# A four-run encoder trunk: half of the second sequence's input projection moved into the first one's head groups, and the last output projection into another run's FFN

## What was changed

1. The norm of run 1's input and run 1's token-major projection come early. The norm runs in gaps of run 0's token-major projection. The 28 token tiles are cut in halves of 12 matmuls, 56 pieces, and from the first step of run 0's linear attention on, each piece stands ahead of one head-group step, on all engines. They are evacuated to spare memory: tokA_early lies where the FFN's temporaries are, the others where run 1's x was. After run 0's gather, ACT issues four SBUF to SBUF copies (tokA, gv, gg, co) and copies vaug. Run 1's rope loads wait for the copies; its tables, head squares and rotations stand between run 0's output adds and in the feature tiles. Stage n = 0 now goes: output projection, feature-major half, FFN.
2. Run 3's output projection stands in run 2's FFN, at the start of pair 8 of 11, in banks 4 to 7, with its norm: sums in pair 8, spread in pair 9, scaled rows on DVE and ACT at the start of pair 10. The FFN of run 3 then follows the last down tiles of run 2. tokA and the temporaries of that norm share memory.
3. In runs 2 and 3 the FFN norm, head squares and rotations are placed anew in the projection (`between`); rotations stand in the feature tiles.
4. Steps: linear attention yields four times instead of three before ktil's transposes, mLSTM seven times instead of four before those of ri, gather three times before it starts. ACT's and DVE's mLSTM streams are cut into more steps.
5. SP stores x nine units behind the last down unit of the run.
6. Waits that compared with counts within a run now count over all runs (g and v banks, act, down tiles).

Cut to its core:

```diff
 def weight_units():
-    units = [(0, "in", u) for u in range(N_IN)]
+    units = [(0, "in", u) for u in range(N_IN)] + [(1, "in", u) for u in range(N_TOK)]
     for n in range(N_RUN):
         late = [(n - 1, "d", FT - 2), (n - 1, "d", FT - 1)] if n else []
-        units += [(n, "out", 0), (n, "out", 1)] + late + [(n, "out", o) for o in range(2, KT)]
+        out = [(n, "out", o) for o in range(KT)]
+        units += out[:2] + late + out[2:] if n < N_RUN - 1 else late
         if n + 1 < N_RUN:
-            units += [(n + 1, "in", u) for u in range(N_IN)]
+            units += [(n + 1, "in", u) for u in range(0 if n else N_TOK, N_IN)]
         for j in range(0, FT, 2):
+            if n == N_RUN - 2 and j == 2 * EARLY_OUT:
+                units += [(n + 1, "out", o) for o in range(KT)]
...
         def _(sp):
...
+            stores = {PLACE[n, "d", FT - 1] + RAW + SPLIT + 2: n for n in range(N_RUN - 1)}
             for u in range(3, len(UNITS)):
                 load_unit(u)
-                n, kind, i = UNITS[u]
-                if kind == "out" and i == 3 and n >= 1:
-                    store_x(n - 1)
+                if u in stores:
+                    store_x(stores[u])
...
         def _(pe):
...
+            def project_tokens(n):
...
+                            if k == KT // 2 - 1:
+                                yield
                         mm.then_inc(in_psum, 1)
+                        yield
...
             def feed_forward(n):
...
                 for pair in range(NP):
+                    if n == N_RUN - 2 and pair == EARLY_OUT:
+                        for o in range(KT):
+                            project_out(n + 1, o)
                     yield from up(n, "g", 2 * pair)
                     yield from up(n, "v", 2 * pair)
                     if pair:
                         yield from down(n, pair - 1)
+                    if n == N_RUN - 2 and pair == EARLY_OUT:
+                        sum_squares(norm_ffn(n + 1))
+                    elif n == N_RUN - 2 and pair == EARLY_OUT + 1:
+                        spread(norm_ffn(n + 1))
...
-                    yield
-                    yield
-                    yield
+                    for _ in range(4):
+                        yield
                     for ht in range(2):
                         pe.wait_ge(gx_used, 4 * b1 + 2)
...
-                for _ in range(4):
+                for _ in range(7):
                     yield
                 pe.wait_ge(rc_ready, n + 1)
...
             def gather(n):
+                for _ in range(3):
+                    yield
                 pe.wait_ge(ml_done, n + 1)
...
-            project_in(0, lambda e: None)
-            for _ in head_groups(0):
+            for p, _ in enumerate(project_tokens(0)):
+                if p == 2 * 8:
+                    sum_squares(norm_in(1))
+                elif p == 2 * 11:
+                    spread(norm_in(1))
+            for _ in project_features(0):
+                pass
+            others = head_groups(0)
+            for _ in range(ATT_PLACES):
+                next(others)
+            for _ in project_tokens(1):
+                next(others)
+            for _ in others:
                 pass
...
+                if n == 0:
+                    for f, _ in enumerate(project_features(1)):
+                        if f == 2:
+                            sum_squares(m)
+                        elif f == 4:
+                            spread(m)
...
         def _(act):
...
             def gather(n):
...
+                if n == 0:
+                    act.wait_ge(act_evac, E_ACT + E_TOK // 2)
+                    act.wait_ge(dve_evac, E_DVE + E_TOK // 2)
+                    for dst, src in ((tokA, tokA_early), (gv, gv_early), (gg, gg_early), (co, co_early)):
+                        act.dma_start(dst[:], src[:]).then_inc(moved, 16)
+                    act.activation(vaug[:, :, :, 0:HD], vaug_early[:], ACT.Copy).then_inc(vaug_moved, 1)
...
+                if n == 0:
+                    split_after(n, "out", 4)
+                    load_rope(1)
+                    split_after(n, "out", 5)
+                    qk_roots(1)
...
         def _(dve):
...
             def feed_forward(n):
...
+                    if n == N_RUN - 2 and pair == EARLY_OUT:
+                        for o in range(KT):
+                            add_out(n + 1, o)
+                            add_square(early_out, o)
+                    elif n == N_RUN - 2 and pair == EARLY_OUT + 2:
+                        for k in range(KT + 1):
+                            scale_rows(early_out, 1 - s, vec[:, l, V_FFN:V_FFN + KT], k)
...
+                if n == 0:
+                    for o in range(2, KT):
+                        add_out(n, o)
+                        if o == 3:
+                            rotary_tables(1)
+                            for tt in range(SB):
+                                head_squares(1, tt)
+                            dve.sem_inc(qk_sums, 1)
+                        elif o == 5:
+                            head_rms(1)
+                        if o >= 5:
+                            rotate(1, o - 5)
...
+                if n == 0:
+                    for k in range(KT):
+                        add_square(m, k)
+                    for f, _ in enumerate(project_features(1)):
+                        if f == 1:
+                            diagonal(m)
+                            for k in range(KT + 1):
+                                scale_rows(m, s, gain, k)
+                        elif f == 5:
+                            rotate(1, SB - 1)
```

More of the change, by code:

```diff
@@ L429, in project_out @@
                 pe.wait_ge(lo_ready, u + 1)
+                first = 4 if n == N_RUN - 1 else 0
                 if o == 0:
@@ new lines, in project_features, with between @@
+            def project_features(n):
+                for e in range(E_TOK, E_ALL):
+                    if e == E_TOK:
+                        split_after(n, "in", N_TOK - 1)
+                    if e % 2 == 0:
+                        evacuate(n, e)
+                        split_after(n, "in", N_TOK + e - E_TOK)
+                    yield
+            def between(n, m, s, p):
+                start = 2 if n else 6
+                e = (p - start) // 4 * 2
+                if p < start or (p - start) % 4:
+                    return
+                if e == 0:
+                    for k in range(KT):
+                        square(m, s, k)
+                elif e == 4:
+                    load_rope(n)
+                elif e == 6:
+                    roots(m)
+                elif e in (10, 12, 14, 16):
+                    high(m, s, e - 10)
+                    high(m, s, e - 9)
+                elif e == 24:
+                    qk_roots(n)
@@ L912, in feed_forward @@
                     yield
+                    if n == N_RUN - 2 and pair == EARLY_OUT:
+                        roots(early_out)
                     init_g(j + 1)
@@ L1155, in _ @@
             split_until(SPLIT)
-            project_in(0, lambda e: None)
-            for _ in head_groups(0):
+            act.wait_ge(x1_loaded, 16)
+            for p, _ in enumerate(project_tokens(0)):
+                between(0, norm_in(1), 1, p)
+            for _ in project_features(0):
+                pass
+            others = head_groups(0)
+            for _ in range(ATT_PLACES):
+                next(others)
+            act.wait_ge(h_ready, (norm_in(1) + 1) * KT)
+            for _ in project_tokens(1):
+                next(others)
+            for _ in others:
                 pass
@@ L1375, in feed_forward @@
                     yield
+                    if n == N_RUN - 2 and pair == EARLY_OUT:
+                        diagonal(early_out)
                     conv_g(j + 1)
@@ L1704, in _ @@
                 scale_rows(0, 0, vec[:, 0, V_MIX:V_MIX + KT], k)
-            project_in(0, lambda e: None)
-            for _ in head_groups(0):
+            for p, _ in enumerate(project_tokens(0)):
+                between(0, norm_in(1), 1, vec[:, 0, V_MIX:V_MIX + KT], p)
+            head_rms(0)
+            for f, _ in enumerate(project_features(0)):
+                if f in (1, 3, 5, 7):
+                    rotate(0, f // 2)
+            others = head_groups(0)
+            for _ in range(ATT_PLACES):
+                next(others)
+            for _ in project_tokens(1):
+                next(others)
+            for _ in others:
                 pass
```

460 lines of the change are left out of this document (265 added, 195 removed).

## The program it belongs to

```python
h = rms_norm(x, norm_mix_g)
proj = h @ w_in                       # 1024 -> 2864 columns, split into 13 parts
attn = axial_gqa_attention(...)       # 8 heads, 2 key/value heads, rotary tables, softmax
gla = gla_mixer(...)                  # 4 heads, gated linear attention, both directions
mls = mlstm_mixer(...)                # 4 heads, mLSTM, both directions
x = x + concatenate([attn, gla, mls]) @ w_out
u = centred_dwconv(rms_norm(x, norm_ffn_g) @ w_up, conv_w, conv_b)   # 1024 -> 2 x 2816
gate, val = split(u, 2)
return x + (silu(gate) * val) @ w_down                               # 2816 -> 1024
```

## Baseline

| what | value |
|---|---|
| median of 3 runs | 3088.08 us (3086.88 to 3100.71) |
| the profiled execution, its own time | 3081.22 us |
| its span, first to last instruction | 3079.4 us |
| PE busy in the span | 2824.8 us (92%) |
| DVE, ACT, POOL busy | 1703.8, 1278.7, 947.7 us (55%, 42%, 31%) |
| mean granted TensorE clock | 0.946 |

### One profiled run, no edit

One profiled execution on the slowest core, in us unless ns is written; L12 is line 12 of the kernel. 1 busy time (PEld: TensorE's weight loads), 2 busy tenths in 40 slices (PEclk: granted clock), 3 DMA queues, 4 the chain that ended last, 5 costly groups with the idle time before them and its releaser, 6 DMA issues.

```text
span 3079.4 us, 39963 instructions
## 1 busy us (share of the span) xinstructions
PE 2824.8 (92%) x16208; PEld 2366.8 (77%) x16208; DVE 1703.8 (55%) x2664; ACT 1278.7 (42%) x1934; POOL 947.7 (31%) x392
## 2 busy tenths in 40 slices
PE   6977569999989999999998999999998999899998
PEld 6956458978768787987877788887876878678887
DVE  3354545537668555536767744554767754345444
ACT  3252423246456333326636532425635543233332
POOL 3410003432222343341222243343222234334442
PEclk9996559999999999999999999999999999899999
DMA  4200002221111222221111223222111132322222
GB/s 151 96 31 1 6 28 73 90 78 49 56 68 59 100 95 103 86 100 42 62 62 47 96 94 106 92 89 72 49 62 54 62 110 89 116 76 89 97 95 75
DMA packets 70910, 231.76 MB, mean 75 GB/s; under 512 B 7608, under 2 KB 9784, under 8 KB 70728
## 3 DMA queue, kind: packets, MB, share of 16 engines
q1 hardware_dynamic: 63824, 216.83, 20.2%
q10 hardware_dynamic: 6904, 12.39, 1.3%
HBM read 220.80 MB, written 8.39 MB: 74 GB/s over the span
## 4 chain that ended last, share of the span: by engine, by line
PE 78%; DVE 14%; ACT 4%; issue 2%; DMA 1%; POOL 0%; SPq 0%; ACTq 0%; DVEq 0%
PE ps L367 21%; PE ps L369 20%; PE ps L368 20%; PE ps L551 4%; PE ps L686 2%; PE ps L560 2%; PE ps L606 2%; PE ps L581 1%; PE ps L613 1%; DVE sqsum L1224 1%; PE ps L596 1%; DVE accv L1317 1%; DVE x L1389 1%; DVE accv L1320 1%; PE ps L537 1%
## 5 line engine op out<-in xcount | busy, mean ns | idle before, releaser
L361 POOL TENSOR_TENSOR wlo<-raw,whi 128x1024 fp32r<-128x1024 f32 x388 | 947.5, 2452 | 2105.9 <-ACT whi L792 2105.8
L367 PE MATMUL ps<-hh,wlo 128*128 128x512 f32 x1952 | 790.2, 405 | 16.3 <-DVE hl L1246 11.3
L369 PE MATMUL ps<-hh,whi 128*128 128x512 f32 x1952 | 769.4, 394 | 0.0
L368 PE MATMUL ps<-hl,whi 128*128 128x512 f32 x1952 | 769.4, 394 | 0.0
L367 PEld LDWEIGHTS ps<-hh,wlo 128*128 128x128 f32 x1952 | 372.7, 191 | 98.5 <-DVE hl L1246 12.9
L792 ACT ACTIVATE whi<-raw 128x1024 fp32r<-128x1024 f32 x388 | 398.7, 1050 | 103.8 <-PE ps L369 53.1
L369 PEld LDWEIGHTS ps<-hh,whi 128*128 128x128 f32 x1952 | 371.6, 190 | 81.3
L368 PEld LDWEIGHTS ps<-hl,whi 128*128 128x128 f32 x1952 | 372.9, 191 | 76.3 <-issue 2.9
L1389 DVE TENSOR_TENSOR x<-x,ps 128x512 f32<-128x512 f32 x352 | 237.5, 686 | 210.3 <-PE ps L369 210.2
L367 PE MATMUL ps<-acth,wlo 128*128 128x512 f32 x704 | 284.2, 404 | 14.4 <-DVE x L1389 9.7
L369 PE MATMUL ps<-acth,whi 128*128 128x512 f32 x704 | 275.7, 392 | 0.0
(11 more groups left out here) (208 smaller groups left out, 3822.3 us busy)
## 6 DMA issues: line engine op xcount, KB each, us to landing
raw<-d_w_ffn SPq DMA_DIRECT2D x264, 512.0 KB, 3.2
raw<-d_w_units SPq DMA_DIRECT2D x124, 512.0 KB, 3.2
d_x_out<-x SPq DMA_DIRECT2D x32, 256.0 KB, 2.0
x<-d_x_in ACTq DMA_DIRECT2D x2, 2048.0 KB, 11.2
x<-d_x_out ACTq DMA_DIRECT2D x2, 2048.0 KB, 12.8
x<-d_x_in SPq DMA_DIRECT2D x8, 256.0 KB, 5.2
x<-d_x_in SPq DMA_DIRECT2D x1, 2048.0 KB, 11.4
mR<-d_sel ACTq DMA_DIRECT2D x4, 400.0 KB
```

What stands on the lines that cost most here:

```text
L361: pool.tensor_tensor(wlo[:, u % SPLIT, :, :], raw[:, u % RAW, :].rearrange("p (k c) -> p k c", k=KT), whi[:, u % SPLIT, :, :].bitcast(F32) ...
L367: pe.matmul(out, stat[1], mov[0], start=first, stop=False)
L368: pe.matmul(out, stat[0], mov[1], start=False, stop=False)
L369: return pe.matmul(out, stat[0], mov[0], start=False, stop=last)
```

## Expected

It took TensorE's waits, and the half clock behind them, as the bound. Its terms summed to -157 us from the profiled 3081.2, giving 2924; with 6.9 for the median the forecast was 2930, range 2875 to 2985.

## On the chip

Run time went down by 2.9%.

The changed kernel takes 3000.7 us (median of 4 runs, 2993.3 to 3012.0) against 3089.8 for the one before beside it: ratio 0.9711, 95% interval 0.968 to 0.9742. It is faster, as forecast, but the forecast was 2930 and its range ended at 2985. The profiled execution took 3001.9 us; the sum of the prediction was 2924 for it, so 78 us have to be accounted for. One of e9's four executions further down, 5140.6 us at a mean clock of 0.877, is left out of its median.

What follows compares the result with a forecast made beforehand.

Steps and rivals of the forecast that it cites:

- The token projection in the serial phase: Run 0's linear attention, mLSTM and gather: takes in run 1's token projection at no cost, 190 against 191.5 us, -1.5.
- What the early projection makes late: Run 0's output projection and run 1's features: copies, rope tables and rotations come late, PE waits for norm sums; +13 us.
- Last output projection: Run 3's output projection moved into run 2's FFN: the lone last norm goes, smaller waits come; -10 us.
- Stores: SyncE's stores of x nine units later: weight units no longer held up, waits before the norm's sums go; -17 us.
- Norm and rotations spread: Token stages of runs 2 and 3: 4.4 and 5.5 us of waits mostly go; -6 us, bounds -10 and +4.
- One more step ahead of ktil's transposes, three ahead of ri's and the gather's: Head groups beside three FFNs: added steps cover 16.3 us of idle each, plus half clock; -50 us, bounds -66 and -20.
- the spacing does not do what it says: FFNs: added FFN work lengthens VectorE's chain, PE waits as before; -10 instead of -50, 2970 us, chance 0.16.

Runs made afterwards that it cites:

- run 1: Not a follow-up: second of the kernel's own runs 0 to 3, with attention, output projection, features and FFN; its FFN took 547.6 us before, 547.2 after.
- run 0: Not a follow-up: first of the kernel's own runs, the first sequence; its attention took 103.9 us before the change, 127.4 after.
- run 3: Not a follow-up: last of the kernel's own runs; its token stage took 88.0 us before the change.
- run 2: Not a follow-up: third of the kernel's own runs; from its FFN to the kernel's end took 977.4 us before the change, 967.5 after.
- e9: Changed kernel with quarter-tile early projection from run 0's attention on, 13 steps at mLSTM's start in runs 1 to 3, run 1's rotations later; 2960.1 us.
- e1: Changed kernel with head-group steps of runs 1 to 3 spaced as in the kernel before; 2986.8 us, ratio 0.9668.
- e10: Changed kernel with quarter-tile early projection from run 0's attention on, steps of runs 1 to 3 as before the change, run 1's rotations later; 2939.4 us.
- e6: Changed kernel with the stores of x of runs 0 and 1 put back where the kernel before issues them; 3008.0 us, ratio 0.9748.
- e17: Changed kernel with GpSimd's split of the FFN's weight units cut to 128 of 1024 columns, low parts of the others stale; 2944.5 us.
- e3: Changed kernel with ScalarE's Silu and Sigmoid of the gates moved from mLSTM's start into linear attention; 2997.1 us, ratio 0.9695.
- e11: Changed kernel without VectorE's four scans at mLSTM's start in runs 1 to 3, so without these row gates; 2994.7 us, ratio 0.9681.
- e13: Changed kernel run and profiled once more with no edit; 2998.9 us, ratio 0.9702.

## Looking back

### Why the prediction was off

*The token projection in the serial phase: right.* 193.2 us against 190 forecast, clock 0.95 in linear attention. Its parts were off by more than its sum: linear attention 86.3 instead of 80, mLSTM 98.6 instead of 102, so the errors partly cancel.

*What the early projection makes late: right in size, partly for another reason.* The stage lost 75.0 us where -90.5, +13 and +2 make -75.5, and the wait before the sums, forecast as 6, is there:
```profile
553.41 0.80 PE L400 MATMUL ps<-ones,sqsum 128*128 128x1 f32 x3 [6.17 <-DVE sqsum L1356]
```
But the copies were not what was late. The page's issues of them (KB, us to landing), and VectorE's first table product:
```profile
tokA<-tokA_early ACTq DMA_DIRECT2D x1, 1536.0 KB, 7.1
...
co<-co_early ACTq DMA_DIRECT2D x1, 512.0 KB, 9.9
```
```profile
518.03 0.95 DVE L1449 TENSOR_TENSOR tabc<-ropec,qkgain 128x256 f32<-128x256 f32 x2 [8.14 <-DMA qkgain<-d_qkg]
```
From the first issue at 485.1 the last copy landed at 487.7 + 9.9 = 497.6, 10.5 us after out(0) began and not 24. The rope tables were late: their loads stand on ScalarE's queue behind the split for output tile 4 and went out at 514.8. VectorE began at 518, 31 us into the stage, close to the 27 that I had for a wrong reason; that the total agrees to half a microsecond is luck. The copies took 12.5 us instead of the 19 of the sum. By the 436 GB/s of the Trainium skill ("SBUF — State Buffer", Summary: rules for kernel authors) an estimate for the 3 MB is some 7 us. The 12.5 lie between the two.

*Last output projection: right.* e1, with the steps of before, ends its last stage 9.2 us earlier than the kernel before (968.2 against 977.4); forecast -10. e10, with the same steps, ends it 5.8 us earlier. The stall at pair 10 is 5.10 us at 2579.79, the bubble 6.21 at 2610.67.

*Stores: right.* -18.2 in two stages against -17; e6 gives 15.7 back.

*Norm and rotations spread: too small.* -12.5 against -6 with a bound of -10. The token stages run at 82.00 busy of 82.00 us. I had left some 2 us of wait in each, and I had read run 2's from run 1's stage as 4.4 us of waits: both ran from first to last matmul in 88.8 us before and 82.5 after, 6.3 less.

*The step that failed: "One more step ahead of ktil's transposes, three ahead of ri's and the gather's", -50, with the added steps put at "no cost".* It came out at +7: FFN(0) and FFN(1) 7.3 and 0.4 us longer than in e1, FFN(2) 0.7 shorter; by the other profiles with the same FFN code it is +14 to +22. The waits that I priced did go. What I left out is the price of the cover. PE has only one bank for each kind of up tile, so every step that I counted as cover for the head group also carries FFN work into the two queues that the head group fills, and PE then waited for accg, accv and x instead: 11.2 us around the start of mLSTM in FFN(1), ri's 2.18 and 0.85 before Rs's matmuls included, and 2.39 behind the gather. The row that I used said it: I quoted VectorE's 22.3 of 24 us around ri's wait and passed over ScalarE's 23.01 beside it (15.82 of 16 after the change). GpSimd's splits do not make these waits, which are as long with thin splits (1.40, 2.79, 2.14 and 4.66 in e17).

The rival "the spacing does not do what it says" came nearest. It still counted on a gain of 10, so the sign was wrong there too, and its reason holds in part: more than VectorE was full. Of the 11.2 us, e3 shows 2.1 to be ScalarE's (accv, with the gates), and e11 shows 3.8 to be the scans' (ri and x), of which 1.3 came back at Rs. How the rest divides between ScalarE's order, VectorE's order and the chain's own latency stays open: no single edit removed it, and gates and splits together were not tried in the spaced form.

*What no term held: attention(0).* Its clock was read as a property of the stage from one profile, and I gave no bound for it. 23.5 us of the 78 are that, and e13 shows that they come and go with the same file. With it, the rival's 2970 comes to 2993, near the measured 3000.7 by a cost that the rival did not hold.

### What to carry to other kernels

Before a wait is priced as gain, ask what the waiting engine would do instead and who feeds that: if the cover is work of the same busy queues, the wait moves and breaks into smaller ones. Here that saved 1 to 2 us of idle time in the second FFN (24.4 and 25.8 against 26.6) and left 20.5 to 37.5 us of half clock there against 20.5. Price a wait by the queue that ends it, and look for instructions of that queue whose time has two values (here 0.69 and 1.27 us), because a neighbour engine can be the cause. And a stage in which TensorE waits often may not have one clock, as attention(0) did not: take both levels into the range, or fill it with useful pieces, which here paid 44 us, more than any other edit of the complete kernel.

### What was not expected of the hardware

VectorE instructions with both inputs in SBUF take longer beside GpSimd's split: the product of accv and accg has a median of 1.265 us, a most of 2.299, and 0.691 and 0.695 where splits are short; the adds into x, with one input in PSUM, take 0.69 beside a split as without. The Trainium skill says so ("SBUF — State Buffer", Who interferes with whom): a VectorE instruction with two inputs in SBUF contends with a GpSimd instruction that reads SBUF, for a pair of ports that one of them holds for a whole instruction. The runs agree, and give its price in this kernel's FFN stages: 47 us in all by the profile of the changed kernel, 54 by its second. GpSimd's own splits stretch too, 3.15 us instead of 2.4. And one file, with the same matmuls, had 88 us of half clock in run 0's attention once and 23 us once.
